# Weight blocks converted ahead in a fused decoder layer on eight cores: ten in place of fifteen, the rest through the weight slots

### Which function is being tuned?

```python
def token_mixer(x, w_in, conv_a_w, w_out_a, conv_b_w, conv_b_bias,
                ln_b_gamma, ln_b_beta, w_out_b, w_o):
    p = jnp.einsum("bsd,dc->bsc", x, w_in)            # w_in: 1024 x 7168
    b_a, c_a, v_a, val_b, gate_b, g_a, g_b = jnp.split(p, splits, axis=-1)
    y_a = b_a * causal_depthwise_conv(c_a * v_a, conv_a_w)       # 3 taps
    y_a = jnp.einsum("bsc,cd->bsd", y_a, w_out_a)
    u = val_b * jax.nn.sigmoid(gate_b)
    u = causal_depthwise_conv(u, conv_b_w) + conv_b_bias         # 31 taps
    u = jax.nn.silu(layernorm(u, ln_b_gamma, ln_b_beta))
    y_b = jnp.einsum("bsc,cd->bsd", u, w_out_b)
    merged = jax.nn.sigmoid(g_a) * y_a + jax.nn.sigmoid(g_b) * y_b
    return jnp.einsum("bsd,de->bse", merged, w_o)

def reference(...):                                   # alpha = 2 ** 0.25
    x = layernorm(alpha * x + token_mixer(x, ...), ln1_gamma, ln1_beta)
    h = jnp.square(jax.nn.relu(x @ w_up))             # 1024 -> 4096
    return layernorm(alpha * x + h @ w_down, ln2_gamma, ln2_beta)
```

### What does the change do?

Before, 14 blocks are converted in the background during the projection (A0 to A5, S30 to S37), WO0 and WO1 during S1A(0), UP0 to UP3 in pass 0 and DN0 to DN3 in pass 1; UP4 to UP7 are stored from their slots in pass 0 and DN4 to DN7 in pass 1. After it, 10 are converted in the background during the projection (A0 to A5, S30 to S33), UP0 to UP2 in pass 1 and DN2 to DN4 in pass 2. S34 to S37, WO0 and WO1 are stored from their slots in pass 0, UP3 to UP7, DN0 and DN1 in pass 1, DN5 to DN7 in pass 2. Until a block has its bf16 copy, each use loads float32 through the converting slot load: 38 such loads in place of 16, with 16 stores from slots in place of 8, and 16 background conversions in place of 24.

Besides, the residual x of chunks 6 and 7 of each pass no longer goes into xft 0 and 1 after chunks 0 and 1 have been used there; it goes into the upper half of apre, whose contents were last read by S3, and is loaded at the end of S3.

```diff
-        BG = {b: 0 for b in range(S30, UP0 + 4)}
-        BG.update({DN0 + k: 1 for k in range(4)})
-        STORE = {UP0 + k: 0 for k in range(4, 8)}
-        STORE.update({DN0 + k: 1 for k in range(4, 8)})
+        BG = {b: 0 for b in list(range(A0, A0 + 6)) + list(range(S30, S30 + 4))}
+        BG.update({UP0 + k: 1 for k in range(3)})
+        BG.update({DN0 + k: 2 for k in range(2, 5)})
+        STORE = {b: 0 for b in range(S30 + 4, A0)}
+        STORE.update({b: 1 for b in range(UP0 + 3, DN0 + 2)})
+        STORE.update({DN0 + k: 2 for k in range(5, 8)})
...
-        xfb = xft + sgt + xft[:2]
-        xfid = [("xft", 0), ("xft", 1), ("xft", 2), ("xft", 3), ("sgt", 0), ("sgt", 1), ("xft", 0), ("xft", 1)]
+        xap = [apre[:, 4 + 2 * k:6 + 2 * k, :].rearrange("p a n -> p (a n)").bitcast(F32) for k in range(2)]
+        xfb = [t[:] for t in xft + sgt] + xap
+        xfid = [[("xft", k)] for k in range(4)] + [[("sgt", k)] for k in range(2)]
+        xfid += [[("apre", 4), ("apre", 5)], [("apre", 6), ("apre", 7)]]
...
                 act(sq[q][:], rbuf[:, e_, :], AF.Square, reads=[(rid, e_)], writes=[("sq", q)])
-                if e_ + 6 < 8:
-                    xload(i, e_ + 6)
...
-                convert(*list(range(A0, UP0))[2 * k + 1:2 * k + 3] if k < 2 else ())
-                if k == 2:
-                    convert(A0 + 5, S30)
-                elif k > 2:
-                    convert(S30 + 2 * (k - 3) + 1, S30 + 2 * (k - 3) + 2)
+                convert(*((A0 + 1, A0 + 2), (A0 + 3, A0 + 4), (A0 + 5, S30), (S30 + 1,),
+                          (S30 + 2,), (S30 + 3,))[k])
             if k == 6:
-                convert(S30 + 7)
...
-            if j in (1, 4):
-                convert(WO0 + j // 4)
...
-                if i == 0 and j in (1, 4):
-                    convert(UP0 + j // 4)
-                if i == 1 and j in (1, 5):
-                    convert(DN0 + j // 5)
+                if i in (1, 2) and j in (1, 5):
+                    convert((UP0 if i == 1 else DN0 + 2) + j // 5)
...
             stage_S3(i, M, s3_each)
+            for e_ in (6, 7):
+                xload(i, e_)
...
-                    if i == 0 and j in (1, 5):
-                        convert(UP0 + 2 + j // 5)
-                    if i == 1 and j in (1, 5):
-                        convert(DN0 + 2 + j // 5)
+                    if i in (1, 2) and j == 1:
+                        convert((UP0 if i == 1 else DN0 + 2) + 2)
```

More of the change, by code:

```diff
@@ L587, in stage_S3 @@
                 each(j)
-        xfb = xft + sgt + xft[:2]
-        xfid = [("xft", 0), ("xft", 1), ("xft", 2), ("xft", 3), ("sgt", 0), ("sgt", 1), ("xft", 0), ("xft", 1)]
+        xap = [apre[:, 4 + 2 * k:6 + 2 * k, :].rearrange("p a n -> p (a n)").bitcast(F32) for k in range(2)]
+        xfb = [t[:] for t in xft + sgt] + xap
+        xfid = [[("xft", k)] for k in range(4)] + [[("sgt", k)] for k in range(2)]
+        xfid += [[("apre", 4), ("apre", 5)], [("apre", 6), ("apre", 7)]]
         def xload(i, e_):
-            S.dma("pool" if e_ < 6 else "act", xfsem[e_], xfb[e_][:], xblk[i, :, e_, :], reads=[],
-                  writes=[xfid[e_]] + ({0: ["ident4"], 1: [("hsm", 0), ("hsm", 1)]}.get(e_, []) if i == 0 else []))
+            S.dma("pool" if e_ < 6 else "act", xfsem[e_], xfb[e_], xblk[i, :, e_, :], reads=[],
+                  writes=xfid[e_] + ({0: ["ident4"], 1: [("hsm", 0), ("hsm", 1)]}.get(e_, []) if i == 0 else []))
         def stage_mix(i, M, R, st_):
@@ L618, in stage_mix @@
                        reads=[("wsl", s)] + [(mid, kc) for kc in range(8)], writes=[("ps", b)])
-                stt(rbuf[:, e_, :], xfb[e_][:], ALPHA, ps[b][:, :], ALU.mult, ALU.add,
-                    reads=[xfid[e_], ("ps", b)],
+                stt(rbuf[:, e_, :], xfb[e_], ALPHA, ps[b][:, :], ALU.mult, ALU.add,
+                    reads=xfid[e_] + [("ps", b)],
                     writes=[(rid, e_)] + ([("ust", 2 * e_), ("ust", 2 * e_ + 1)] if i == 0 else []))
```

### What does the profiler show before the change?

How to read it: one execution, slowest core, us unless ns; L and a number is a source line. 1 busy time by engine, 2 the same in 40 slices (tenths; PEclk the granted TensorE clock), 3 DMA queues, 4 the chain that set the end, 5 groups by cost and what they waited for, 6 DMA issues and landing times.

```text
span 2278.2 us, 33259 instructions; the slowest of 8 cores (2259.3 to 2278.2 us)
## 1 busy us (share of the span) xinstructions
PE 2159.3 (95%) x11568; PEld 961.8 (42%) x11568; DVE 865.2 (38%) x1199; ACT 903.1 (40%) x1422; POOL 625.4 (27%) x524
## 2 busy tenths in 40 slices
PE   6997699999997999999999999999999999999896
PEld 2443244443443444444444444444444444444342
DVE  2211154551346233651346034803381237323604
ACT  1111132354324633454335533462346334642562
POOL 1000022330426042421433043404350426030321
PEclk9998899999998999999999999999999999999998
DMA  9999759599886778655566447555665556445452
GB/s 153 140 136 132 187 162 195 188 187 198 207 204 177 200 161 260 198 176 159 190 200 183 156 175 217 180 171 176 188 187 175 177 167 212 140 148 175 139 185 74
DMA packets 107828, 400.69 MB, mean 176 GB/s; under 512 B 13712, under 2 KB 54928, under 8 KB 68752
## 3 DMA queue, kind: packets, MB, share of 16 engines
q1 hardware_dynamic: 84672, 306.21, 42.8%
q0 software_dynamic: 12624, 73.47, 20.7%
q10 hardware_dynamic: 10368, 18.88, 2.6%
HBM read 425.78 MB, written 58.79 MB: 213 GB/s over the span
## 4 chain that ended last, share of the span: by engine, by line
PE 73%; DVE 8%; DMA 7%; SPq 7%; issue 2%; POOL 1%; ACT 1%; DVEq 0%; ACTq 0%; POOLq 0%
PE ps L272 68%; SPq L101 7%; PE ps L424 4%; DVE sgt L295 3%; DMA yblk<-tt 1%; DMA wbf<-wsl 1%; DMA wsl<-wbf 1%; DMA h<-wblk 1%; DVE cvb L282 1%; DMA wsl<-wblk 1%; DMA xft<-xblk 1%; DVE sumS L282 1%; DVE cvh L300 1%; POOL sumQ L282 1%; POOL tt L282 1%
## 5 line engine op out<-in xcount | busy, mean ns | idle before, releaser
L272 PE MATMUL ps<-xbf,wsl 128*128 128x512 bf16 x2624 | 599.1, 381 | 10.8 <-DVE apre L282 6.0
L272 PE MATMUL ps<-bx,wsl 128*128 128x512 bf16 x2560 | 571.0, 380 | 7.6 <-ACT bx L278 7.3
L272 PE MATMUL ps<-h,wsl 128*128 128x512 bf16 x2496 | 545.6, 380 | 9.8 <-DMA wsl<-wblk 9.6
L278 ACT ACTIVATE tA<-ps 128x512 f32<-128x512 f32 x448 | 264.7, 594 | 436.8 <-PE ps L272 403.1
L272 PEld LDWEIGHTS ps<-xbf,wsl 128*128 128x128 bf16 x2624 | 253.2, 98 | 327.3 <-issue 33.5
L272 PEld LDWEIGHTS ps<-bx,wsl 128*128 128x128 bf16 x2560 | 249.2, 98 | 316.4 <-issue 21.7
L272 PEld LDWEIGHTS ps<-h,wsl 128*128 128x128 bf16 x2496 | 244.6, 98 | 307.0 <-issue 14.9
L282 POOL TENSOR_TENSOR tt<-tt,rstd 128x512 f32<-128x512 f32 x178 | 243.5, 1368 | 99.3 <-ACT rstd L278 76.9
L272 PE MATMUL ps<-xbf,h 128*128 128x512 bf16 x1024 | 233.8, 391 | 38.3 <-DVE cvb L295 18.9
L282 POOL TENSOR_TENSOR tt<-res,mu 128x512 f32<-128x512 f32 x112 | 158.4, 1414 | 389.0 <-DMA yblk<-tt 203.5
L282 POOL TENSOR_TENSOR tt<-u,mu 128x512 f32<-128x512 f32 x66 | 90.1, 1366 | 593.7 <-ACT mu L278 539.8
(11 more groups left out here) (66 smaller groups left out, 1150.4 us busy)
## 6 DMA issues: line engine op xcount, KB each, us to landing
wsl<-wbf SPq DMA_DIRECT2D x240, 1024.0 KB, 6.0
rep<-u0d SPq DMA_DIRECT2D x256, 135.0 KB, 3.9
wbf<-wblk POOLq DMA_DIRECT2D x24, 1024.0 KB, 23.7
wsl<-wblk POOLq DMA_DIRECT2D x16, 1024.0 KB, 15.3
yblk<-tt ACTq DMA_DIRECT2D x56, 256.0 KB, 6.0
xbf<-xblk POOLq DMA_DIRECT2D x13, 1024.0 KB, 13.8
xft<-xblk POOLq DMA_DIRECT2D x32, 256.0 KB, 6.5
wbf<-wsl SPq DMA_DIRECT2D x8, 1024.0 KB, 19.5
```

Of the source, the lines that this page charges most:

```text
L272: last = e.matmul(bank_ap, lhsT=l, rhs=r, start=(start and idx == 0), stop=(stop and idx == n - 1))
L278: S.op("act", lambda e: e.activation(out=out, in_=in_, func=func, bias=bias, scale=scale), reads=reads, writes=writes)
```

### How long did it take before?

| what | value |
| --- | --- |
| time, median of 3 runs | 2285.79 us (2278.91 to 2288.07) |
| profiled execution, its time | 2279.74 us |
| its span, slowest core (3) | 2278.2 us |
| spans of the 8 cores | 2259.3 to 2278.2 us |
| TensorE busy, share of the span | 2159.3 us, 95% |
| VectorE, ScalarE, GpSimd busy | 38%, 40%, 27% |
| stretch 60 to 180 us: TensorE busy, DMA share | 120.0 of 120 us, 1.01 |
| stretch 180 to 240 us: TensorE busy, clock, DMA share | 37.3 of 60 us, 0.83, 1.00 |
| stretch 240 to 300 us: TensorE busy, clock, DMA share | 48.0 of 60 us, 0.88, 0.67 |
| stretch 360 to 420 us: TensorE busy, DMA share | 60.0 of 60 us, 0.91 |
| stretch 540 to 600 us: TensorE busy, DMA share | 50.2 of 60 us, 0.93 |
| chain that ended last: TensorE, DMA, SyncE queue | 73%, 7%, 7% of the span |
| of it, loads of residual x into xft | 1% |

### What happened to the run time?

Change in run time: -1.3%.

The changed kernel takes 2260.11 us (median of 4 runs, 2256.01 to 2274.43) against 2286.93 us before: a ratio of 0.9866, 95% interval 0.9818 to 0.9914. In a second measurement of both kernels the ratio was 0.9858, interval 0.9789 to 0.9928. The ratios compare fast runs alone: one of the four runs before, 2381.72 us, was slow, and the other three took 2278.91 to 2288.07 us. The medians of these three and of the four after give 0.989, inside the interval.

The account below looks back on a forecast made before the run. TensorE was taken to bound the kernel nearly everywhere, the DMA engines where the change acts. The terms -32 + 5 + 15 + 1 - 3 = -14 us from 2285.8 gave 2271 us, range 2250 to 2290.

Parts of the forecast that it names:

- its term: Projection: a gain entered as -32 us in the sum, from losing four conversions of 1.05 MB.
- a gain of 3 us: Earlier residual loads: they shorten a chain mostly hidden behind TensorE, 3 us gained.
- 30 us for the projection: Projection: 30 of the 41 us on the path expected back, up to 38.
- its slower rival of 2298 us: Passes 0 and 1: store-held slots stall GpSimd's queue and norm work, 45 us in place of 21; slower, chance 0.13.
- the saturated rate: Projection: four conversions cost about 27 us of DMA time at the mean, more at the rate of full engines.
- expected to lose 5 us: S3(0): six blocks, S34 to WO1, come where loads were plain; about 5 us lost behind three blocks of lead.
- About the same 10 us: Up and down of pass 0: 16 converting loads without stores, same DMA time as before, so about the same loss.
- forecast to lose 15 us: Pass 1, up and down: seven stored blocks, six more converting loads take some 135 us of DMA in 112 us.
- a term of 1 us: Pass 2: a loss of 1 us, given without a reason.

Follow-up runs that it names:

- The projection part of the change alone: Against the kernel before, S34 to S37, WO0 and WO1 move from background conversion to slot loads with a store, nothing else: ratio 0.9922, 2261.01 us.
- the rest of the change without it: Against the changed kernel, S30 to S37, WO0 and WO1 go back to background conversion: ratio 1.0076, interval 1.0046 to 1.0105.

### Why was the prediction right, and where it was off?

The change made the kernel faster, 2286.9 to 2260.1 us (ratio 0.9866, 0.9818 to 0.9914); 2271 us were forecast, with a range of 2250 to 2290. The path was right, and some of the nearness is luck, since errors of both signs cancel: the projection came out 6 us better than its term, up and down of pass 0 13 us and S3(0) 5 us better, while passes 1 and 2 each came out 6 us worse, mix(0) with S1A(1) 4 us worse, and a gain of 3 us did not come. (The forecast also names 30 us for the projection and then adds up 32, and its slower rival of 2298 us adds up to 2296.)

**The main cause is the backlog of the DMA engines in the projection.** Before, their busy share was 1.00 to 1.01 from 60 to 240 us, and TensorE, from about 190 us on, waited 34.7 us for the stores of u and their way back (core 3). VectorE, which fills the buffers of these stores, stood still until they had landed (core 3, 150 to 300 us: total us, times, longest):

```profile
DVE apre L295 <- DMA u0d<-apre: 41.4, 5, 10.7
DVE res L295 <- DMA u0d<-res: 17.8, 4, 9.4
```

After the change there is no such wait on core 3, and on no core more than 9 us. The 24 stores from apre on core 3, before and after (KB each, median us to landing):

```profile
u0d<-apre SPq DMA_DIRECT2D x24, 128.0 KB, 18.9
...
u0d<-apre SPq DMA_DIRECT2D x24, 128.0 KB, 6.2
```

With four conversions fewer in that stretch (and two fewer in S1A(0), the stage that follows) the DMA share from 180 to 240 us falls to 0.79, about 4 us of TensorE's wait are left, and S1A(0) begins at 261.7 us in place of 299.8 (median of 8 cores). With twelve blocks converted in place of ten it begins at 273.1 us. The projection part of the change alone makes the kernel faster by a ratio of 0.9922 (0.9900 to 0.9945); the rest of the change without it is slower, 1.0076 (1.0046 to 1.0105); on one chip the part alone and the whole change measured 0.9871 and 0.9858.

**Right: what is lost where.** The forecast was that most of the stall in the projection comes back as a gain, that TensorE's lower clock in that stretch comes back with it (0.83 to 0.97 from 180 to 240 us), and that pass 1 pays for it.

**The projection was mis-sized.** The forecast counted 32 us: 27 us for four blocks of 1.05 MB at a mean of 6.4 us per MB, and some more for what it called the saturated rate, which no row priced. The measured gain is 38 us. The price of a block depends on how full the engines are: going from ten blocks to twelve cost 5.7 us each, from twelve to fourteen 13.4 us each.

**S3(0) was expected to lose 5 us; it lost nothing.** It takes 61.0 to 61.4 us as before. That is owed to the other part of the change: with the same six stored blocks, but with UP0 and UP1 still converted in S3(0), it takes 77.8 us, since GpSimd's next load waits 33.7 us for a store to free its slot; the stores land after 30.5 us in place of 12.8. So the two parts don't add up. The projection part needs the room that the new order makes in S3(0), and that order has its price later. Mix(0) and S1A(1), which the forecast left out, lost 4 to 6 us; on core 3 TensorE waited 6.5 us there for plain loads. With four of the six blocks stored in place of all six, the two took 60.8 us, as before.

**"About the same 10 us" in up and down of pass 0 was wrong: the loss vanished.** The step that failed was to call the DMA time of the stage the same as before and so to keep its loss. Up(0) and down(0) fell from 131.3 to 118.5 us (median of 8 cores). On core 3, before and after (us; busy us and instructions of PE, PEld, DVE, ACT, POOL; granted clock; DMA share; GB/s):

```profile
482.00:613.00 131.00, 121.24 (x618) 53.32 (x616) 27.23 (x41) 56.62 (x92) 31.95 (x35) 0.97 0.97 205
...
449.00:568.00 119.00, 119.00 (x622) 53.39 (x621) 28.44 (x35) 57.42 (x93) 32.59 (x36) 1.00 0.96 187
```

The DMA engines were busy for 0.97 of 131 us before, about 127 us, and for 0.96 of 119 us after, about 114 us: both stretches issue seventeen weight loads, but the four stores of UP4 to UP7 have left. These 114 us fit into TensorE's own work. With the stores went the held slots too: the loads now wait only until TensorE has read their slot, while before they waited 51.4 us for stores (core 3, 482 to 613 us):

```profile
POOL wsl L101 <- DMA wbf<-wsl: 51.4, 4, 21.4
```

The chain of the kernel before, in order of time (start us, us, what), has a load of 17.5 us behind a store of 32.2 us, and then TensorE:

```profile
532.91 32.16 DMA wbf<-wsl
566.21 17.53 DMA wsl<-wblk
583.88 42.03 PE ps L272 x194
```

How much of the 13 us is owed to the shorter DMA time and how much to the freed slots, no run separates.

**Pass 1 was forecast to lose 15 us and lost 21.** The mechanism was right: seven stored blocks and six converting loads make up(1) and down(1) 18 us longer (119.5 to 137.8). The forecast had 135 us of DMA time there; on core 3 the engines were busy for 0.95 of 138 us, about 131 us, after 0.75 of 119 us before. Here too loads waited for stores to free their slots, 21.5 us in all, and no run takes the two apart.

**Pass 2 was forecast to lose 1 us and lost 7.** The step that failed was a term of 1 us, put down without a reason, in which the background conversions of that pass had no price. What costs time are the two background conversions in S3(2) and the one in S1A(3). In the stretch in which the first two run, a store of y takes 10.6 us to land in place of 6.2 (core 3, median of 8 stores); GpSimd, which needs the buffer, is late with the sums for the next norm, and TensorE waits for these in S1A(3), 54.4 us in place of 47.2. With all background conversions after the projection taken away, S1A(3) took 46.6 us. The Trainium skill, "DMA: Bandwidth & Descriptors", section "Rules for kernel authors", says that DMAs issued from different engines run on the same 16 DMA engines and interleave; the trace agrees, since stores on ScalarE's queue are slowed, 6.2 to 10.6 us, by conversions on GpSimd's.

**The earlier loads of residual chunks 6 and 7 were forecast to gain 3 us and gained nothing that shows.** In passes 3 to 6, where nothing else differs, mix takes 13.8 us and S1A 46.6 to 46.9 us in both kernels, and the time from S3(3) to the end is 1147.9 us before and 1147.0 us after.

On the median core these add to -38 in the projection, -8 in pass 0, +21 in pass 1 and +7 in pass 2, about -18 us. The last matmul of the median core ends 11.7 us earlier in the first profile, in which two cores were held back by their clock, and 17.4 us earlier in the second. The timed medians, which go by the slowest core, differ by 27 us; the interval of the ratio reaches down to 20 us. That difference was not followed up. Nor is it shown that the whole change beats its projection part: on one chip they lie some 3 us apart, well inside their intervals.

### What carries over to other kernels?

Background work is free only while the engine that does it has slack: look for the stretch where the DMA share is 1 and the main engine starts to wait at its end, and move just enough work out of it for the wait to go (here four conversions for 38 us). Price the place it goes to by the DMA time that it already has and by what is held meanwhile: sixteen converting loads for up and down ran at a DMA share of 0.96 without loss, twelve of them with four plain loads and four stores did not (0.97), and two conversions delayed the small stores beside them. Try the parts of such a change alone and together: here one part by itself gained 41 us in the projection and gave 24 back in pass 0, and the other part by itself cost time.

### What did the runs show of the hardware that was not expected?

A DMA share of 1 is not yet a wait: up(0) after the change ran at 1.01 with TensorE busy throughout, while the projection before stalled at 1.00.

Two cores of one profiled execution of the changed kernel, 4 and 5, ran at a granted clock of 0.81 for over 100 us, which is neither of the two levels of 1.2 and 2.4 GHz (0.5 and 1). The stretches of core 5 (us, busy of PE, PEld, DVE, ACT, POOL, granted clock, DMA share, GB/s):

```profile
180.00:240.00 60.00, 55.84 (x422) 25.89 (x421) 11.72 (x25) 12.05 (x27) 1.05 (x2) 0.92 0.78 155
240.00:300.00 60.00, 60.00 (x404) 24.62 (x402) 23.14 (x42) 14.97 (x26) 1.69 (x1) 0.81 0.59 143
300.00:360.00 60.00, 59.42 (x308) 25.20 (x307) 31.21 (x49) 17.68 (x30) 26.24 (x24) 0.81 0.63 143
```

TensorE was busy 55.84 of the 60 us in which the clock fell, and 60.00 and 59.42 us in the next two stretches. Cores 6 and 7 of the same die stood at 1.00 from 240 to 300 us, with TensorE busy 59.0 and 58.5 us. It cost these two cores some 20 us: their S1A(1) began at 413.3 and 413.8 us, that of the other six at 389.8 to 397.8. In the second profile of the same kernel all cores lie between 0.982 and 0.989 over the whole span. What grants that clock stays open.
